# Expert gate/up in three one-pass products on 128 block partitions, results taken by ScalarE, router in two column tiles

## The diff under test

The two plain products go; all eight k steps of gate/up are split, so that a block takes 24 one-pass products in three sweeps over k (high x high, low x high, high x low). A block's 96 rows lie on 128 partitions, three of every four, and the products, transposes, gather and scatter take 128 partitions; copies of turned rows skip each fourth column. The down result is scaled by ScalarE alone, 1024 columns at once, and no more half by VectorE. The router's two halves of the tokens go to two column tiles of one bank. The orders of the steps on ScalarE and VectorE stay, but for the removed `down` of VectorE. GpSimd zeroes `x_parts`, `act_parts` and `oneh` once, and the order of ranks in `iots` is new.

```diff
-CUT_K = 6
+BANKS, LIVE, WIDE = P // 4, 3, 4
...
+        def live(v):
+            return v.rearrange("p k (g q) -> p k g q", q=WIDE)[:, :, :, 0:LIVE]
+        def live_of(v):
+            return v.rearrange("p (k g q) -> p k g q", g=BANKS, q=WIDE)[:, :, :, 0:LIVE]
...
             def turn(b):
                 a.wait_ge(turned, b + (1 + RING))
-                a.copy(x_parts[:, 0, 0:HALF_K, :].rearrange("p k n -> p (k n)"), pair[1][:, 0, 0:HALF_K * SLOTS]).then_inc(x_hi, 1)
-                a.copy(hX.rearrange("p k n -> p (k n)"), pair[1][:, 1, (CUT_K - HALF_K) * SLOTS:HALF_K * SLOTS])
-                a.copy(x_parts[:, 0, HALF_K:CUT_K, :].rearrange("p k n -> p (k n)"),
-                       pair[1][:, 1, 0:(CUT_K - HALF_K) * SLOTS]).then_inc(turned_a, 1)
+                a.copy(live(x_parts[:, 0, 0:HALF_K, :]), live_of(pair[1][:, 0, 0:HALF_K * P])).then_inc(x_hi, 1)
+                a.copy(live(x_parts[:, 0, HALF_K:KD, :]), live_of(pair[1][:, 1, 0:HALF_K * P])).then_inc(turned_a, 1)
...
                 a.copy(gu_his[r % PAIR].rearrange("p s k f -> p s (k f)"), WG[r][:, :, 0:HALF_K * FE]).then_inc(gu_hi, 1)
-                a.copy(hi_more[:, r % PAIR].rearrange("p s k f -> p s (k f)"), WG[r][:, :, HALF_K * FE:CUT_K * FE]).then_inc(gu_hi, 1)
+                a.copy(hi_more[r % PAIR][:, :, :, :].rearrange("p s k f -> p s (k f)"), WG[r][:, :, HALF_K * FE:KD * FE]).then_inc(gu_hi, 1)
...
-                a.activation(yX[r][0:SLOTS, 0:512], pair[2][0:SLOTS, 0, :], ACT.Copy, scale=swl[0:SLOTS, r:r + 1]).then_inc(down_a, 1)
+                a.activation(halves(yX[r]), pair[2][:, :, :], ACT.Copy, scale=swl[:, r:r + 1]).then_inc(down_a, 1)
...
-                    v.tensor_tensor(GU_LO[r][:, :, HALF_K * FE:CUT_K * FE], WG[r][:, :, HALF_K * FE:CUT_K * FE],
-                                    hi_more[:, r % PAIR].bitcast(F32).rearrange("p s k f -> p s (k f)"), ALU.subtract).then_inc(gu_lo, 1)
+                    v.tensor_tensor(GU_LO[r][:, :, HALF_K * FE:KD * FE], WG[r][:, :, HALF_K * FE:KD * FE],
+                                    hi_more[r % PAIR][:, :, :, :].bitcast(F32).rearrange("p s k f -> p s (k f)"), ALU.subtract).then_inc(gu_lo, 1)
...
-            def down(r, b):
-                v.wait_ge(down_made, b + (1 + RING))
-                v.wait_ge(sidx_ready, b + 2)
-                v.tensor_scalar(yX[r][0:SLOTS, 512:D], pair[2][0:SLOTS, 1, :], swl[0:SLOTS, r:r + 1], None, ALU.mult).then_inc(down_d, 1)
...
-                        ins = pe.matmul(pair[p][0:NE, h, 0:HALF], rw[:, k, :], h3[:, k, h * HALF:(h + 1) * HALF],
+                        ins = pe.matmul(bank[q][h * NE:(h + 1) * NE, 0:SIDE_N], rw[:, k, :], h3[:, k, h * SIDE:h * SIDE + SIDE_N],
...
-                    ins = pe.transpose(pair[1][:, k // 4, (k % 4) * SLOTS:(k % 4 + 1) * SLOTS], g3[0:SLOTS, k, :], ident[0:SLOTS, 0:SLOTS])
+                    ins = pe.transpose(pair[1][:, k // 4, (k % 4) * P:(k % 4 + 1) * P], g3[:, k, :], ident[:, :])
...
-            def gate_up_whole(r, b, q, first=False):
...
-                for k in range(CUT_K, KD):
-                    pe.matmul(gu_out, hX[:, k - CUT_K, :], w[:, :, k, :], start=k == CUT_K, stop=False, skip_group_check=True)
...
+            def gate_up(r, b, first=False):
...
+                for k in range(KD):
+                    if k % HALF_K == 0:
+                        pe.wait_ge(gu_hi, b * 2 + 1 + k // HALF_K)
+                    pe.matmul(gu_out, x_parts[:, 0, k, :], hi[k], start=k == 0, stop=False, skip_group_check=True)
                 pe.wait_ge(turned_d, b + 1)
...
+                for k in range(KD):
+                    pe.matmul(gu_out, x_parts[:, 1, k, :], hi[k], start=False, stop=False, skip_group_check=True)
+                for k in range(KD):
+                    if k % HALF_K == 0:
+                        pe.wait_ge(gu_lo, b * 2 + 1 + k // HALF_K)
+                    ins = pe.matmul(gu_out, x_parts[:, 0, k, :], w[:, :, k, :], start=False, stop=k == KD - 1, skip_group_check=True)
...
-                gate_up_whole(j, b, i)
                 turn_act(b - 1)
...
-                gate_up_parts(j, b)
+                gate_up(j, b)
                 turn((j + 1) % PAIR, b + 1, i * (RING // PAIR) + (j + 1) // PAIR)
```

More of the change, by code:

```diff
@@ L24 @@
 HALF = NT // 2
+SIDE = 2 * P
+SIDE_N = NT - SIDE
 TT = SEQ // P
@@ L249, in product_order @@
     o += [(("x2", m), "dve") for m in range(KD)]
-    o += [("rt", "act"), (("xR", 0), "act"), ("rtT", "act")]
+    o += [("rt", "act", 1), (("xR", 0), "act"), ("rtT", "act")]
     o += [(("xR", t), "act") for t in range(1, NTT)] + [("nb3", "act")]
@@ L293, in trunk @@
             pass
-        with nc.sbuf_tensor("unused_C", [P, 6144], F32), nc.sbuf_tensor("hi_more", [P, PAIR, 2, CUT_K - HALF_K, FE], F32R) as hi_more:
+        with nc.sbuf_tensor("unused_C", [P, 6144], F32), nc.sbuf_tensor("hi_more0", [P, 2, HALF_K, FE], F32R) as hi_more0:
             pass
@@ L302, in trunk @@
             pass
-        with nc.sbuf_tensor("unused_L3", [P, 10872], F32), nc.sbuf_tensor("x_parts", [P, 2, CUT_K, SLOTS], F32R) as x_parts:
+        with nc.sbuf_tensor("unused_L3", [P, 10872], F32), nc.sbuf_tensor("x_parts", [P, 2, KD, P], F32R) as x_parts:
             pass
-        with nc.sbuf_tensor("unused_L4", [P, 12216], F32), nc.sbuf_tensor("act_parts", [P, 2, KF, SLOTS], F32R) as act_parts:
+        with nc.sbuf_tensor("unused_L6", [P, 4096], F32), nc.sbuf_tensor("hi_more1", [P, 2, HALF_K, FE], F32R) as hi_more1:
+            pass
+        hi_more = [hi_more0, hi_more1]
+        with nc.sbuf_tensor("unused_L4", [P, 12920], F32), nc.sbuf_tensor("act_parts", [P, 2, KF, P], F32R) as act_parts:
             pass
@@ L310, in trunk @@
             pass
-        regL = sb("regL", [P, 14640])
+        regL = sb("regL", [P, 15528])
         par = sb("par", [P, NROWS])
@@ L400, in trunk @@
         gwt = view(regC, 7680, NTT, NE)
-        rows = [view(regL, D * min(t, TT), D) for t in (0, 1, 2, 4, 4)]
+        rows = [view(regL, at, D) for at in (0, D, 2 * D, 6144, 6144)]
         h3, rsb = view(regL, 0, KD, NT), xT[:, 0, :]
@@ L404, in trunk @@
         hrow = [hflat[:, D * t:D * (t + 1)] for t in range(TT)] + [view(regL, 4160, D)]
-        sA = view(regL, 5120, KF, NT)
+        sA = view(regL, 14488, KF, NT)
         m8 = view(regL, 6160, NTT, NG * 8)
@@ L433, in trunk @@
         ET = view(regL, 8032, P)
-        oneh = view(regL, 8160, NTT * SLOTS // 2).bitcast(BF16).rearrange("p (t n) -> p t n", t=NTT)
+        oneh = view(regL, 14168, NTT * P // 2).bitcast(BF16).rearrange("p (t n) -> p t n", t=NTT)
         whole, part = view(regL, 8400, NTT, 2), view(regL, 8410, NTT, NE)
@@ L443, in trunk @@
         gath = [view(regL, 8824 + D * j, D) for j in range(PAIR)]
[L444 to L447, removed]
+        logT = view(regL, 13944, SIDE_N)
+        sil = view(regL, 8160, FE)
+        act = view(regL, 13432, FE)
         yX = [view(regL, 0 + D * j, D) for j in range(RING)]
@@ L500, in trunk @@
         turned, turned_a, turned_d, gu_made, silu_b, act_b = (sem(s) for s in ("turned", "turned_a", "turned_d", "gu_made", "silu_b", "act_b"))
-        at_made, at_taken, down_made, down_a, down_d, sidx_ready = (
-            sem(s) for s in ("at_made", "at_taken", "down_made", "down_a", "down_d", "sidx_ready"))
+        at_made, at_taken, down_made, down_a, sidx_ready = (
+            sem(s) for s in ("at_made", "at_taken", "down_made", "down_a", "sidx_ready"))
         sco_ones, at_hi, wd_hi, wd_lo = sem("sco_ones"), sem("at_hi"), sem("wd_hi"), sem("wd_lo")
@@ L754, in _ @@
                                channel_multiplier=-1).then_inc(consts, 1)
+            ranks = iots.rearrange("p (a b m c i) -> p a b m c i", a=2, b=2, m=4, c=2)
             for out, pattern, base, up in ((first3, [[SLOTS, RING]], 1, 0), (iot8, [[1, NG]], 0, 0), (iotp, [[0, 1]], 0, 1), (j3, [[RING, 48]], 0, 0),
-                                           (iots, [[1, 16], [16, SLOTS // 16]], 0, 0), (whole[:, :, 0], [[P, NTT]], -FAR, 0),
+                                           *((ranks[:, :, j, :, c], [[8, 2], [2, 4], [32, LIVE]], 16 * (j ^ c) + c, 0) for j in range(2) for c in range(2)),
+                                           (whole[:, :, 0], [[P, NTT]], -FAR, 0),
                                            (whole[:, :, 1], [[0, NTT]], 0, 1)):
@@ L765, in _ @@
                 pool.memset(gath[j], 0.0).then_inc(gath_zero, 1)
+            pool.memset(x_parts[:, :, :, :].bitcast(F32), 0.0).then_inc(gath_zero, 1)
+            pool.memset(act_parts[:, :, :, :].bitcast(F32), 0.0).then_inc(gath_zero, 1)
+            pool.memset(oneh, 0.0).then_inc(gath_zero, 1)
             pool.wait_ge(row_table, 1)
-            pool.wait_ge(gath_zero, PAIR)
+            pool.wait_ge(gath_zero, PAIR + 3)
             n_turns = turns(pool)
@@ L777, in gather @@
                 pool.sem_inc(clear, 1)
-                pool.indirect_dma_start(gath[g][0:SLOTS, :], None, h_rows,
```

(117 more changed lines are left out.)

## The program it belongs to

```python
scores = sigmoid(h @ w_r)                  # (520, 1024) @ (1024, 64); 8 of 64 experts for each token
for tok, wt, e in blocks:                  # rows of one expert, in blocks
    xb = h[tok]                            # gather, 1024 wide
    a = silu(xb @ w_gate[e]) * (xb @ w_up[e])     # 256 wide each
    acc[tok] += (a @ w_down[e]) * wt[:, None]     # scatter-add
```

## Baseline

| what | value |
|---|---|
| time, median of 3 | 1105.15 us (1104.37 to 1106.2) |
| profiled execution: time, span | 1107.92 us, 1106.2 us |
| granted TensorE clock, mean | 0.98 |
| PE busy | 1059.6 us (96%) |
| PEld busy | 784.0 us (71%) |
| DVE busy | 803.6 us (73%) |
| ACT busy | 632.1 us (57%) |
| POOL busy | 246.3 us (22%) |
| DMA | 301.70 MB, mean 273 GB/s |
| chain that ended last | PE 89%, DMA 5%, DVE 2%, ACT 2% |

### Profiler output for the unedited kernel

How to read it: one execution, slowest core, us unless ns; L and a number is a source line. 1 busy time by engine, 2 the same in 40 slices (tenths; PEclk the granted TensorE clock), 3 DMA queues, 4 the chain that set the end, 5 groups by cost and what they waited for, 6 DMA issues and landing times.

```text
span 1106.2 us, 18400 instructions
## 1 busy us (share of the span) xinstructions
PE 1059.6 (96%) x5865; PEld 784.0 (71%) x5865; DVE 803.6 (73%) x1581; ACT 632.1 (57%) x932; POOL 246.3 (22%) x204
## 2 busy tenths in 40 slices
PE   6999999999999899999999999999999999999991
PEld 5999458998589685566666666666666666666670
DVE  4733834537544444799998989899899988989893
ACT  4384343433743613666676667666766666666763
POOL 1001220211000102314323223322323233233331
PEclk6999999999999999999999999999999999999996
DMA  9601336070970916899999999999999999999945
GB/s 296 232 1 43 142 132 229 3 308 26 419 254 15 398 61 183 251 333 358 366 367 365 367 373 366 366 362 364 372 370 361 361 365 369 351 366 368 347 128 172
DMA packets 63558, 301.70 MB, mean 273 GB/s; under 512 B 13176, under 2 KB 15844, under 8 KB 36887
## 3 DMA queue, kind: packets, MB, share of 16 engines
q1 hardware_dynamic: 47038, 261.93, 61.7%
q0 software_dynamic: 16480, 39.24, 15.0%
HBM read 282.65 MB, written 36.17 MB: 288 GB/s over the span
## 4 chain that ended last, share of the span: by engine, by line
PE 89%; DMA 5%; DVE 2%; ACT 2%; issue 1%; SPq 1%; DVEq 0%; POOLq 0%; ACTq 0%
PE pair L180 18%; PE pair L2007 15%; PE pair L2032 15%; PE pair L1998 10%; PE pair L2014 8%; PE pair L1756 5%; PE pair L1985 5%; PE pair L1660 3%; DMA regB<-in_exp_w_down 2%; PE pair L1958 1%; PE pair L1838 1%; PE pair L2021 1%; PE pS L1970 1%; DMA regA<-in_w_in 1%; PE pair L1846 1%
## 5 line engine op out<-in xcount | busy, mean ns | idle before, releaser
L794 POOL DMA_INDIRECT acc_rows<-regL x64 | 120.5, 1883 | 416.6 <-DMA acc_rows<-regL 259.3
L2032 PE MATMUL pair<-hi_parts,act_parts 128*96 128x512 f32 x512 | 163.2, 400 | 1.2 <-DVE act_parts L1598 1.2
L2007 PE MATMUL pair<-hi_parts,x_parts 128*96 128x512 f32 x512 | 132.4, 401 | 0.0
L2032 PEld LDWEIGHTS pair<-hi_parts,act_parts 128*96 128x96 f32 x512 | 79.6, 165 | 28.2 <-DVE act_parts L1598 1.3
L2007 PEld LDWEIGHTS pair<-hi_parts,x_parts 128*96 128x96 f32 x512 | 79.8, 165 | 27.8 <-issue 1.9
L778 POOL DMA_INDIRECT regL<-h_rows,regL x67 | 76.5, 1142 | 61.6 <-DVE regL L1444 31.2
L180 PE MATMUL pair<-h_hi,w_parts 128*128 128x260 f32 x384 | 82.4, 283 | 0.4 <-DVE y_lo L1196 0.4
L1594 DVE TENSOR_TENSOR regB_lo<-regB,hi_parts 128x2048 fp32r<-128x2048 f32 x32 | 73.1, 2284 | 10.8 <-ACT hi_parts L1110 10.8
L1594 DVE TENSOR_TENSOR regA_lo<-regA,hi_parts 128x2048 fp32r<-128x2048 f32 x32 | 73.1, 2284 | 7.7 <-ACT hi_parts L1110 7.6
L1604 DVE TENSOR_SCALAR regL<-pair,regL 96x512 f32<-96x512 f32 x64 | 47.7, 746 | 40.9 <-PE pair L2032 40.8
L1092 ACT ACTIVATE regL<-pair 96x256 f32<-96x256 f32 x64 | 24.3, 379 | 92.4 <-PE pair L2014 92.4
(11 more groups left out here) (363 smaller groups left out, 2411.3 us busy)
## 6 DMA issues: line engine op xcount, KB each, us to landing
regA<-in_exp_w_gate SPq DMA_DIRECT2D x32, 1024.0 KB, 10.5
regA<-in_exp_w_up SPq DMA_DIRECT2D x32, 1024.0 KB, 18.3
regA<-in_exp_w_down SPq DMA_DIRECT2D x32, 1024.0 KB, 19.8
regB<-in_exp_w_down SPq DMA_DIRECT2D x32, 1024.0 KB, 19.3
regB<-in_exp_w_gate SPq DMA_DIRECT2D x16, 1024.0 KB
regB<-in_exp_w_up SPq DMA_DIRECT2D x16, 1024.0 KB
regC<-in_exp_w_gate SPq DMA_DIRECT2D x16, 1024.0 KB, 10.3
regC<-in_exp_w_up SPq DMA_DIRECT2D x16, 1024.0 KB, 20.5
```

The lines of the kernel that those rows point to most:

```text
L794: pool.indirect_dma_start(acc_rows, bass.IndirectOffsetOnAxis(ap=sidx[0:SLOTS, r:r + 1].bitcast(U32), axis=0), yX[r][0:SLOTS, :], None, bo ...
L2007: pe.matmul(gu_out, x_parts[:, x, k, :], hi, start=False, stop=False, skip_group_check=True)
L2032: ins = pe.matmul(pair[2][0:SLOTS, h, :], act_parts[:, x, k, :], w[:, k, h * 512:(h + 1) * 512], start=k == 0 and s == 0, stop=k == KF - 1 ...
```

## Expected

The prediction took a loop through ScalarE's copies and roundings to bound each block at 10.3 us: 63 blocks at +0.33 us give +21 us, the router returns about 2 us, so 1124 us, range 1101 to 1141.

## Timing with the edit

New time over old: 1.0189, so slower.

The changed kernel takes 1127.13 us (median of 4 runs, 1125.86 to 1127.99) against 1105.22 us before (1104.37 to 1106.2): it is slower by 21.9 us. The ratio on record is 1.0189, with a 95% interval of 1.0168 to 1.0211 (the two medians alone give 1.0198): clear of noise, and close to 2%. The profiled execution has a span of 1125.9 us at a mean granted clock of 0.985.

What follows compares the result with a forecast made beforehand.

Steps and rivals of the forecast that it cites:

- TensorE alone saves: In each block on TensorE: six more one-pass products cost 1.40 us, plain products of 1.77 us go, -0.37 us before wider transposes.
- The loop through ScalarE: In each block: copies, roundings, 20 products and transposes give a 10.3 us period; TensorE waits some 0.4 us for the second rounding.
- If ScalarE's roundings come early enough ... 1094 us: Strongest way to faster: TensorE never waits, -0.37 us less 0.2 for wider transposes gives some -11 us; faster had chance 0.18.
- VectorE near 9.8 us a block: VectorE in each block, with a low part twice as long and no down half: near 9.8 us, so it does not help.
- The router's gain of about 2 us: In the router: its column tiles, if they run side by side, give back about 2 us.
- its sum of +19 us: Whole kernel: 63 blocks at +0.33 us give +21 us, less about 2 us from the router; slower had chance 0.77.

## Afterwards

### Why the prediction was right in the outcome, and where its steps missed

The prediction said slower, 1124 us; the kernel took 1127.13 us for 1105.22 before. The main cause is as it was forecast, one new wait: with all of gate/up in one-pass products, TensorE wants the second half of an expert's rounded weights after four products, and ScalarE has them 0.6 us too late, in every block. With TensorE's order alone changed so that it wants them four products later, the kernel took 1108.84 us, 18 of the 22 us less.

- **TensorE alone saves.** The forecast was that six more one-pass products cost 1.40 us for plain products of 1.77, less 0.2 us for wider transposes. The saving is there, but no run shows the 0.2 us: eight transposes take 0.80 us with 96 rows (703.20 to 704.00) and 0.79 us with 128 (701.31 to 702.10). The period of 10.38 us less the wait of 0.6 leaves some 9.8 us of TensorE's own work, for 9.98 before.
- **The loop through ScalarE.** Forecast: copies, two roundings, 20 products and the transposes close a loop of 10.3 us with a wait of about 0.4 us. Measured: 10.37 us and a wait of 0.6. The chain was right; the wait was sized too small, mostly since TensorE comes to it 3.92 us after the first copy, where the forecast's numbers put it at about 4.14 (708.4 - 704.26). In a block without a hitch the period was 9.98, and 10.02 on average, so a block got 0.35 to 0.39 us longer; over the 59 blocks in the steady part it is 20.6 us.
- **Both halves of that wait are needed.** Making the rounding 0.94 us longer in the kernel before, with the plain products kept, gave 1106.37 us for 1104.2 (ratio 1.0013, 0.9995 to 1.003). There the two plain products, 1.77 us on operands that need no rounding, hid it: a slack of 1.0 us. The change brought the need 0.77 us forward and the rounding 0.82 us back.
- **"If ScalarE's roundings come early enough ... 1094 us".** This other side, given as the strongest way to a faster kernel, would not have been reached by that alone: with the wait gone the kernel took 1108.84 us, and its 59 steady periods 591.35 us, as in the kernel before. The prediction put VectorE near 9.8 us a block, with no working shown. That is about its busy time in this run (58.2 to 59.1 us of 60, or 9.7 to 9.8 us a block), but with its small gaps VectorE fills the old period of some 9.97 us, and TensorE's weight loads wait 0.41 us a block for its second low part, which is twice as long now. Taking the 9.8 us for a period that VectorE could keep is the step that missed. A second limit may lie close by, and was not tested: a scatter starts when the one before has landed, and landing (9.2 us, median) and restart (0.9 us) come to about 10 us. With half of the down result put back on VectorE the kernel took 1146.13 us at a period of 10.70, so the 0.6 us a block that VectorE stands idle in the changed kernel could not take the 0.67 us more.
- **The router's gain of about 2 us** was too low and was then lost. The transposes behind the router were through about 3.2 us earlier, and the blocks began 5.0 us earlier; some 1.4 us of that are a fall of TensorE's clock that the kernel before has ahead of the blocks. But the two blocks that also carry a piece of the shared expert took 4.55 us longer: TensorE waited 2.3 and 0.76 us for results of ScalarE, and behind the longer wait the granted clock was 0.50, which made that piece 1.7 us longer (5.30 us for 3.60). The prediction had no term for these blocks and none for the clock. That its sum of +19 us came within 3 us of +21.9 is in part luck: the longer period was forecast rightly, and the errors of the other two pieces, some 3 us too little gained and 4.55 us lost, largely cancel.

### What to carry to other kernels

Products that can run on unprepared operands hide the preparation of the others; when they are replaced by cheaper ones that need it, compare when the prepared part is ready with when it is first wanted, counted from the last common event, in the old and the new order. A saving on the busiest engine is worth at most the distance to the next loop, here none: ScalarE's chain came out 0.4 us above the old period and VectorE's at it. The idle time of an in-order engine between two waits is not by itself room for more work: here 0.6 us of it could not take 0.67 us without a longer period.

### What the runs showed of the hardware

The router's 16 fp32 products with 64 weight columns ran at twice the pace in two column tiles, at a granted clock of 1.00 both times. The first half of the router (eight products, two records each) before and after (start us, length us):

```profile
358.47 3.72 PE L1907 MATMUL pair<-regL,regC 128*64 128x260 f32 x16
```

```profile
358.75 2.00 PE L1913 MATMUL pair<-regL,regC 128*64 128x264 f32 x16
```

The Trainium skill says in "TensorE: Matmul & The Clock Gate", under "Why this matters for your kernels", that products whose outputs lie in distinct column groups run concurrently. The trace agrees: 3.72 us became 2.00 us, a factor of 1.86 for two tiles, and the records start in pairs every 0.22 us, where before one started every 0.22 us.

The slot table's bf16 weight loads got shorter with more columns, 96 before and 128 after (duration ns min/median/max, first and last start us, forms):

```profile
L1970 PEld LDWEIGHTS pS<-regL x335: 119/125/125, 413.5 to 1068.8; 128*96 128x96 bf16 x168
```

```profile
L1977 PEld LDWEIGHTS pS<-regL x335: 95/95/101, 410.3 to 1088.8; 128*128 128x128 bf16 x168
```

125 ns became 95 ns. The Trainium skill says in "TensorE: Matmul & The Clock Gate", under "Weight-path perf modes", that a fast weight load is on when the weights number 128 and are not FP32; the trace agrees for the bf16 loads. The fp32r loads of the down products, which the profile lists as f32, got longer, 165 ns with 96 columns and 188 ns with 128. With 512 columns streaming, neither length showed in the pace: ten products in 2.34 us before, 0.234 us each, and eight in 1.87 us after, 0.234 us each.
